# Final norm inside the last embedding stage, and down weights dealt in pairs of rows

**Trace summary.** One profiled execution on the slowest core, in us unless ns is written; L12 is line 12 of the kernel. 1 busy time (PEld: TensorE's weight loads), 2 busy tenths in 40 slices (PEclk: granted clock), 3 DMA queues, 4 the chain that ended last, 5 costly groups with the idle time before them and its releaser, 6 DMA issues. The chain is left out here.

```text
span 2339.1 us, 44654 instructions
## 1 busy us (share of the span) xinstructions
PE 1993.4 (85%) x17288; PEld 1338.0 (57%) x17288; DVE 783.3 (33%) x1999; ACT 485.6 (21%) x1040; POOL 92.2 (4%) x127
## 2 busy tenths in 40 slices
PE   6999999999997777787768989999977777777687
PEld 4466655566645666566654445554456656656553
DVE  2444555544413422211213346550034222122122
ACT  4333233333012000000003224330020000000021
POOL 1110111110000000000001000000000000000010
PEclk8999999999998999988999999999989999898888
DMA  3423323322144999999995011104159999999931
GB/s 94 98 59 66 78 52 78 63 49 72 52 167 162 401 422 423 423 424 422 426 417 178 19 50 32 27 22 167 59 222 419 421 424 424 423 425 422 418 110 45
DMA packets 187442, 511.90 MB, mean 219 GB/s; under 512 B 60064, under 2 KB 127840, under 8 KB 170848
## 3 DMA queue, kind: packets, MB, share of 16 engines
q1 hardware_dynamic: 160288, 485.41, 54.5%
q10 hardware_dynamic: 24768, 16.94, 2.2%
q0 software_dynamic: 2304, 8.39, 1.0%
HBM read 485.86 MB, written 24.81 MB: 218 GB/s over the span
## 5 line engine op out<-in xcount | busy, mean ns | idle before, releaser
L380 PE MATMUL bank<-w_ring,big 128*32 128x128 f32 x8064 | 295.8, 308 | 153.4 <-DMA w_ring<-in_moe_w_down 151.4
L380 PEld LDWEIGHTS bank<-w_ring,big 128*32 128x32 f32 x8064 | 260.2, 124 | 203.7 <-DMA w_ring<-in_moe_w_down 137.1
L1895 PE MATMUL bank<-hT,w_ring 128*128 128x512 f32 x768 | 344.3, 599 | 0.0
L364 PE MATMUL bank<-big 128*128 128x128 f32 x2048 | 286.9, 299 | 25.5 <-DVE dest_now L304 25.5
L364 PEld LDWEIGHTS bank<-big 128*128 128x128 f32 x2048 | 263.4, 209 | 54.9 <-issue 40.5
L439 DVE TENSOR_TENSOR um<-bank,half 128x128 f32<-128x128 f32 x128 | 37.3, 292 | 593.5 <-ACT sg L476 592.9
L1895 PEld LDWEIGHTS bank<-hT,w_ring 128*128 128x128 f32 x768 | 143.3, 192 | 160.6 <-issue 160.6
L1347 PE MATMUL bank<-w_ring,big 128*128 128x512 f32 x400 | 175.0, 598 | 4.5 <-DMA w_ring<-in_gdn_w_out 3.5
L397 PE MATMUL bank<-w_ring,hTe 128*32 128x256 f32 x2016 | 135.8, 387 | 45.8 <-DVE hTe L451 45.8
L480 ACT ACTIVATE y<-bank 128x256 f32<-128x256 f32 x128 | 49.1, 383 | 447.7 <-PE bank L397 444.0
L1347 PEld LDWEIGHTS bank<-w_ring,big 128*128 128x128 f32 x400 | 76.0, 192 | 99.2 <-issue 93.6
(11 more groups left out here) (349 smaller groups left out, 2330.8 us busy)
## 6 DMA issues: line engine op xcount, KB each, us to landing
w_ring<-in_moe_w_gate_up SPq DMA_DIRECT2D x127, 2048.0 KB, 24.5
w_ring<-in_moe_w_down SPq DMA_DIRECT2D x127, 1024.0 KB, 23.9
rows_out<-y ACTq DMA_DIRECT2D x516, 32.0 KB, 5.4
w_ring<-in_gdn_w_in SPq DMA_DIRECT2D x16, 1024.0 KB, 6.4
w_ring<-in_gdn_w_in SPq DMA_DIRECT2D x16, 512.0 KB, 4.9
w_ring<-in_ple_w_gate SPq DMA_DIRECT2D x16, 512.0 KB, 13.7
w_ring<-in_mla_w_out SPq DMA_DIRECT2D x12, 512.0 KB, 9.6
w_ring<-gdn_decay_rows SPq DMA_DIRECT2D x8, 512.0 KB, 9.9
```

The lines of the kernel that those rows point to most:

```text
L364: last = pe.matmul(g.bank[k // 4][:, P * (k % 4):P * (k % 4 + 1)], dealt(g.xn[:, t, :])[:, k, :], m.sel[:, t, :], start=t == 0, stop=t == ...
L380: last = pe.matmul(g.bank[2 + j][32 * q:32 * q + 32, 0:P].rearrange("p (h c) -> p h c", h=2), m.xT[side][:, k, SLOTS * e:SLOTS * (e + 1)], ...
L1895: last = pe.matmul(g.bank[PROJ[tile]][:, :], weights(tile)[:, k, :], g.hT[:, k, :], start=k == 0, stop=k == KD - 1)
```

**Old kernel.**

| what | value |
| --- | --- |
| median of 3 runs | 2338.21 us (2336.96 to 2340.91) |
| the profiled execution's own time | 2341.03 us |
| its span in the trace | 2339.1 us |
| mean granted TensorE clock | 0.937 of full speed |
| PE, DVE, ACT busy | 85%, 33%, 21% of the span |
| DMA packets, bytes | 187442, 511.90 MB, mean 219 GB/s |

**Computes.**

```python
for i in range(DEPTH):                       # DEPTH = 2
    ...
    h = rms_norm(x, norm_ffn_g[i])
    # 64 experts, 2 per token: (silu(h @ w_gate) * (h @ w_up)) @ w_down[e],
    # w_gate_up[e] is 1024 x 512, w_down[e] is 256 x 1024, float32
    x = x + hierarchical_moe(h, moe_router_group[i], moe_router_expert[i],
                             moe_w_gate_up[i], moe_w_down[i])
    gate = jax.nn.sigmoid(rms_norm(x, norm_ple_g[i]) @ ple_w_gate[i])
    x = x + (p[i] @ ple_w_proj[i]) * gate
return rms_norm(x, final_norm_g)
```

**Modification.** It has two parts. The down weights are loaded with rows 2p and 2p + 1 on partition p, so that a partition's 8 KB are adjacent in memory where they were two pieces of 4 KB; the gate/up products take their weight columns in the matching order, every second column of a part (a stride of two numbers where it was one). `stage_final` is gone: in the second layer's `stage_ple` the gain is loaded after the third tile's rows are added, the scale of tiles 0 to 2 is computed before the last sigmoid and that of tile 3 at the end, VectorE scales tiles 0 and 1 before its last gated step and tiles 2 and 3 after it, and each tile is stored when it is scaled.

```diff
--- before.py
+++ after.py
@@ -278,10 +278,10 @@
 
     if isinstance(e, int):
         gu, dn = a["moe_w_gate_up"][layer, e], a["moe_w_down"][layer, e]
-        gu, dn = gu.rearrange("(p k) f -> p k f", k=KD), dn.rearrange("(i p) d -> p i d", p=P)
+        gu, dn = gu.rearrange("(p k) f -> p k f", k=KD), dn.rearrange("(p i) d -> p i d", i=2)
     else:
         gu = a["moe_w_gate_up"][layer, bass.ds(e, 1)].rearrange("a (p k) f -> p (a k) f", k=KD)
-        dn = a["moe_w_down"][layer, bass.ds(e, 1)].rearrange("a (i p) d -> p (a i) d", p=P)
+        dn = a["moe_w_down"][layer, bass.ds(e, 1)].rearrange("a (p i) d -> p (a i) d", i=2)
     sp.dma_start(m.gu[buf], gu).then_inc(signal, 16)
     if down_free:
         sp.wait_ge(*down_free)
@@ -375,10 +375,10 @@
                     pe.wait_ge(S["um"], NBUF * it + i - 1)
                     pe.wait_ge(S["sg"], NBUF * it + i - 1)
                 for k in range(KD):
-                    w = m.gu[buf][:, k, :].rearrange("p (h q c) -> p q h c", h=2, q=4)
+                    w = m.gu[buf][:, k, :].rearrange("p (h a c i) -> p i a h c", h=2, a=2, i=2)
                     for q in range(4):
                         last = pe.matmul(g.bank[2 + j][32 * q:32 * q + 32, 0:P].rearrange("p (h c) -> p h c", h=2),
-                                         m.xT[side][:, k, SLOTS * e:SLOTS * (e + 1)], w[:, q], start=k == 0, stop=k == KD - 1)
+                                         m.xT[side][:, k, SLOTS * e:SLOTS * (e + 1)], w[:, q // 2, q % 2], start=k == 0, stop=k == KD - 1)
                 last.then_inc(S["gu"], 1)
 
             def down(it, i):
@@ -536,10 +536,10 @@
                 pe.wait_ge(m.over_w[layer], 32 * (it + 1))
                 pe.wait_ge(S["xT"], it + 1)
                 for k in range(KD):
-                    w = m.gu[0][:, k, :].rearrange("p (h q c) -> p q h c", h=2, q=4)
+                    w = m.gu[0][:, k, :].rearrange("p (h a c i) -> p i a h c", h=2, a=2, i=2)
                     for q in range(4):
                         last = pe.matmul(g.bank[2][32 * q:32 * q + 32, 0:P].rearrange("p (h c) -> p h c", h=2),
-                                         m.xT[0][:, k, 0:SLOTS], w[:, q], start=k == 0, stop=k == KD - 1)
+                                         m.xT[0][:, k, 0:SLOTS], w[:, q // 2, q % 2], start=k == 0, stop=k == KD - 1)
                 last.then_inc(S["gu"], 1)
                 pe.wait_ge(S["h2"], it + 1)
                 pe.matmul(g.bank[4][:, 0:2 * SLOTS], m.h2[0][:, :, :].rearrange("p h c -> p (h c)"),
@@ -637,7 +637,7 @@
     act.activation(s.proj[:, t, 512 * h:512 * (h + 1)], g.bank[P_BANKS[n]][:, :], ACT.Copy).then_inc(S["p_taken"], 1)
 
 
-def stage_ple(nc, g, m, a, layer, wsem, pp, load_next):
+def stage_ple(nc, g, m, a, layer, wsem, pp, load_next, out=None):
 
 
     s = ple_memory(g)
@@ -650,6 +650,9 @@
     pr = [rows[:, 1, 0, 512 * i:512 * (i + 1)] for i in range(2)]
     steps = [(t, h) for t in range(T) for h in range(2)]
     turn_bank = (4, 6, 4, 6)
+    if out is not None:
+        final_rs, gain_in, fin, sent = (g.sem(f"final_{n}") for n in "rstd gain_in rows sent".split())
+        final_gain, final_rstd = rows[:, 2, 0, :], g.ss2
     with nc.Block() as block:
         @block.sync
         def _(sp):
@@ -658,6 +661,13 @@
                     sp.wait_ge(got[t][k], 16)
             if load_next:
                 load_next(sp)
+            if out is not None:
+                sp.wait_ge(added, 6)
+                sp.dma_start(final_gain, a["final_norm_g"].partition_broadcast(P)).then_inc(gain_in, 16)
+                for t in range(T):
+                    sp.wait_ge(fin, t + 1)
+                    sp.dma_start(out[0, t * P:(t + 1) * P, :], rows[:, t, 1, :]).then_inc(sent, 16)
+                sp.wait_ge(sent, 16 * T)
 
         @block.gpsimd
         def _(pool):
@@ -731,6 +741,13 @@
                 act.wait_ge(*ready)
                 act.activation(rows[:, t, 1, :], g.x[:, t, :], ACT.Square, accum_out=g.ss[:, t:t + 1]).then_inc(signal, 1)
 
+            def final_scales(frm, to, done):
+
+                act.wait_ge(after, to)
+                act.activation(g.lnss[:, frm:to], g.ss[:, frm:to], ACT.Ln, scale=1.0 / D, bias=g.eps[:, 0:1]).then_inc(final_rs, 1)
+                act.wait_ge(final_rs, done + 1)
+                act.activation(final_rstd[:, frm:to], g.lnss[:, frm:to], ACT.Exp, scale=-0.5).then_inc(final_rs, 1)
+
             take_p(act, g, s, pp, 2)
             take_p(act, g, s, pp, 3)
             square(0, (added, 2), squares)
@@ -753,7 +770,11 @@
                 act.activation(sg[n % 2], g.bank[n % 4][:, :], ACT.Sigmoid, scale=g.rstd[:, t:t + 1]).then_inc(sig, 1)
                 if h == 0 and t > 0:
                     square(t - 1, (add, 2 * t), after)
+                    if out is not None and t == T - 1:
+                        final_scales(0, T - 1, 0)
             square(T - 1, (add, 2 * T), after)
+            if out is not None:
+                final_scales(T - 1, T, 2)
 
         @block.vector
         def _(dve):
@@ -782,6 +803,13 @@
                 dve.wait_ge(mul, n + 1)
                 xv = g.x[:, t, 512 * h:512 * (h + 1)]
                 dve.tensor_tensor(xv, xv, pr[n % 2], ALU.add).then_inc(add, 1)
+
+            def finish(t):
+                if t == 0:
+                    dve.wait_ge(gain_in, 16)
+                dve.wait_ge(final_rs, 4 if t == T - 1 else 2)
+                dve.scalar_tensor_tensor(out=rows[:, t, 1, :], in0=g.x[:, t, :], scalar=final_rstd[:, t:t + 1],
+                                         in1=final_gain, op0=ALU.mult, op1=ALU.mult).then_inc(fin, 1)
 
             add_rows(0)
             add_rows(1)
@@ -802,39 +830,16 @@
             gated(6)
             if layer == 0:
                 take(1, 1)
+            if out is not None:
+                finish(0)
+                finish(1)
             gated(7)
             if layer == 0:
                 take(2, 1)
                 take(3, 1)
-
-
-def stage_final(nc, g, a, out):
-
-    rs, gin = g.sem("final_rstd"), g.sem("final_gain_in")
-    fin, sent = g.sem("final_rows"), g.sem("final_sent")
-    gb = g.big[:, 4096:5120]
-    with nc.Block() as block:
-        @block.sync
-        def _(sp):
-            sp.dma_start(gb, a["final_norm_g"].partition_broadcast(P)).then_inc(gin, 16)
-            for t in range(T):
-                sp.wait_ge(fin, t + 1)
-                sp.dma_start(out[0, t * P:(t + 1) * P, :], g.xn[:, t, :]).then_inc(sent, 16)
-            sp.wait_ge(sent, 16 * T)
-
-        @block.scalar
-        def _(act):
-            act.activation(g.lnss[:, :], g.ss[:, :], ACT.Ln, scale=1.0 / D, bias=g.eps[:, 0:1]).then_inc(rs, 1)
-            act.wait_ge(rs, 1)
-            act.activation(g.rstd[:, :], g.lnss[:, :], ACT.Exp, scale=-0.5).then_inc(rs, 1)
-
-        @block.vector
-        def _(dve):
-            dve.wait_ge(rs, 2)
-            dve.wait_ge(gin, 16)
-            for t in range(T):
-                dve.scalar_tensor_tensor(out=g.xn[:, t, :], in0=g.x[:, t, :], scalar=g.rstd[:, t:t + 1],
-                                         in1=gb, op0=ALU.mult, op1=ALU.mult).then_inc(fin, 1)
+            if out is not None:
+                finish(2)
+                finish(3)
 
 
 HEADS = 16
@@ -2411,9 +2416,8 @@
                 stage_experts(nc, g, m, a, layer, ple_w[layer], pp)
                 stage_overflow(nc, g, m, a, layer)
                 stage_ple(nc, g, m, a, layer, ple_w[layer], pp,
-                          (lambda sp: load_mla_in(sp, ml, a, mla_w_in)) if layer == 0 else None)
-        with semaphores_of(nc, g):
-            stage_final(nc, g, a, out)
+                          (lambda sp: load_mla_in(sp, ml, a, mla_w_in)) if layer == 0 else None,
+                          out if layer == 1 else None)
 
 
 _INS = ['x', 'p', 'positions', 'norm_mix_g', 'norm_ffn_g', 'norm_ple_g', 'gdn_w_in', 'gdn_conv_w', 'gdn_a_log',
```

**Estimate beforehand.** The prediction took DMA to bound the expert stages. From 2338.2 us it subtracted 8.4 us for fewer packets and 4.5 us for the tail, giving 2325 us, range 2314 to 2335 us.

**After the run.** Change in run time: -0.38%.

The kernel after took 2328.82 us (median of 14 runs, 2323.14 to 2334.44), the kernel before 2337.78 us on the same chips (14 runs, 2333.93 to 2341.6). The ratio is 0.9962 with a 95% interval of 0.995 to 0.9973: 9 us faster (6 to 12 us). The forecast was 2325 us. All ratios here compare executions in the faster of two states that the chip shows; only the last experiment had slower ones (two of six), and its median is over all six.

A forecast was written before the change was run, and what follows sets the result against it.

The forecast's parts named there:

- the expert stages are bound by DMA: Expert stages: DMA engines set the pace at 423 GB/s, TensorE waits 151.4 us for down weights; cheaper packets shorten the path.
- The price per packet of 8.7 ns: Expert stages' DMA: cost beside bytes, solved from two queues; 128 fewer packets save 0.07 us per expert, 8.4 us in all.
- the whole rate reaches the end: Saturated expert stretches: the packet saving of about 120 experts, 8.4 us, was taken off the kernel's time in full.
- The tail, 4.5 us: After the last add: block's start, gain's load and three scalings leave the path, saving 4.5 us; end at about 2334.6.
- the further table load: Before the last sigmoid: Ln and Exp for tiles 0 to 2 force it; 1.28 us lost if it waits behind the last product.
- The way to a slower kernel: Gate/up products: stride of two doubles their 295.8 us, adding about 142 us, 2467 us; chance of slower by over 0.2%: 0.07.

The follow-up runs named there:

- the last experiment: Kernel before with each expert's gate and up load cut into four transfers of 32 partitions each, packets still 16 KB: 3039.66 us, ratio 1.2959.

**Why the prediction was right, and where a term was off.**

The main cause of the 9 us is two separate savings, each measured by itself. With the final norm moved into the last embedding stage alone, the kernel took 2331.99 us against 2337.64 (5.6 us, ratio 0.9975, 0.9958 to 0.9992). With the down weights dealt in pairs of rows alone, in packets of 8 KB, it took 2334.03 us (3.6 us, ratio 0.9985, 0.9969 to 1.0). They add up to the whole.

- **That the expert stages are bound by DMA, so that cheaper packets shorten them.** Right. The rate in 900 to 1200 us rose from 423 to 426 GB/s with shares that still sum to over 100%. A dealt kernel whose down load was cut back to packets of 4 KB fell to 423 GB/s and took 2342.44 us, 8.4 us more than with packets of 8 KB. One whose gate and up weights came in 4 KB instead of 16 KB fell to 411 GB/s and took 2364.47 us.
- **The price per packet of 8.7 ns, and 8.4 us from it.** This term was over-sized. By the rates, an expert's 3.28 MB (2 MB, 1 MB and 128 KB of results) take 300 x 3.277 / 127.02 = 7.740 us before and 300 x 3.277 / 127.83 = 7.691 us after: 0.049 us less, which is 0.049 x 16 / 128 = 6.1 ns per packet, and 5.8 us over about 118 experts. The second expert stage (127.04 and 127.94 MB in 300 us) gives 6.8 ns and 6.4 us. Measured in time were 3.6 us, with an interval up to 7.2 us; against the dealt kernel with 4 KB packets, which also has 16 more ends of transfers per expert, it was 8.4 us (about 4 to 11), so the times alone bound the term loosely and the rates carry the judgement. The price had been solved from two queues, one with the weights and one with the stores of 1 KB. It isn't wrong for every packet: gate and up weights in 4 KB instead of 16 KB take 300 x 3.277 / 123.39 = 7.967 us per expert, 8.4 ns for each of 384 further data packets and 48 ends of transfers. The ends don't explain the difference, since 16 further ones per expert moved the rate by 0.1 MB in 300 us or less, 6 ns each. Why merging 4 KB packets saves less per packet than cutting 16 KB ones costs stays open.
- **That the whole rate reaches the end.** Not shown. From the first product on a ring buffer to the last one's start, the two stages took 472.7 and 472.7 us before, 470.7 and 472.0 us after, and 468.7 and 472.3 us with the dealing alone, where about 3 us each were to be had. In the last stretch the gain in rate isn't there: in the 20 us that begin 32 to 33 us before the last product of the second stage the kernels before and after both move 420 GB/s (the last column of these rows, before and after):

```profile
2180.90:2200.90 20.00, 14.32 (x254) 10.05 (x252) 2.37 (x8) 1.59 (x5) 0.00 (x0) 0.74 1.01 420
```

```profile
2175.80:2195.80 20.00, 11.41 (x226) 8.39 (x214) 2.72 (x9) 1.44 (x5) 0.00 (x0) 0.83 1.01 420
```

These are single executions: the first product, ahead of which nothing was changed, starts at 758.1 us before, 754.3 after and 757.6 with the dealing alone. A cost of the strided columns of 1 or 2 us isn't excluded either. So where the missing 2 us go, if they are missing, stays open.
- **The tail, 4.5 us.** Right in its path, a little small: 14.47 us from the last add to the end became 9.42 us, 5.05 us less. Square, two table loads, one scaling and one store are left; the barrier, the gain's load (3.57 us) and three of four scalings left the path. The estimate took the scale from a start set by the gain's landing (3.66 us); without that wait ScalarE needs 3.1 us (2323.48 to 2326.58).
- **That the further table load might give back 1.28 us.** It didn't: the load for the last sigmoid started at 2318.14, before the product that the sigmoid waits for had ended (2320.12), and was done 0.72 us before the sigmoid. The Trainium skill, page "ScalarE: Activation LUTs", section "What ACT_TABLE_LOAD costs", states about 1283 ns for the load. The trace agrees with 1.28 us. In the same place the Trainium skill adds a drain of about 1380 ns to every switch. The trace doesn't show it: a load that starts at 2323.48 is followed by its activation at 2324.78.
- **The way to a slower kernel, strided columns that double 295.8 us of products.** It didn't come. The median product went from 273 to 276 ns. The group's busy time of 306.6 us isn't the stride's doing: with the dealing alone, at the same stride, it was 292.7 us, with 154.0 us of idle time, against 295.8 and 153.4 us before. A dealt kernel and an undealt one, both with the down load cut in two, moved the same 126.92 MB in 300 us.

**What to carry to other kernels.**

Where the DMA shares sum to 100% over a long stretch, adjacent rows on one partition are worth having: here packets of 8 KB for 4 KB, for 1 of an expert's 3 MB, gave 0.6% of the rate, and packets of 4 KB for 16 KB, for the other 2 MB, took 2.9% of it. The strided columns that this asked of TensorE cost 1% of a product, and TensorE was waiting for DMA anyway. Take a price per packet from two loads that differ only in packet size where there are such, and look at the ends of the stage apart from its middle: here the gain in rate was not seen in the last 33 us. A last stage behind a barrier is the other thing to look for: what in it doesn't need the last tile (a gain's load, the first tiles' scale, scaling and stores) fits into the gaps of the stage before, here for 5 us.

**What the runs showed of the hardware that was not expected.**

- **Loads to 32 partitions each ran at about half the rate.** Four transfers of 32 partitions in place of one of 128 for the gate and up weights, with the same 16 KB packets, brought the expert stage from 423 to 237 GB/s while the engines' records stayed busy (97.0% in the loading queue), and the kernel from 2337.96 to 3039.66 us. The Trainium skill, page "SBUF — State Buffer", section "Door 1: The DMA port swizzle", states that partitions 0 to 31 reach 8 of 16 ports, with an asymptote of about 218 GB/s. This trace agrees in the main: 237 GB/s with a third of the weights still loaded to all 128 partitions. If that third and the results still moved at 423 GB/s, the gate and up weights came at about 190 GB/s, an estimate (3.277 MB at 237 GB/s are 13.8 us, of which 1.18 MB at 423 GB/s take 2.8), somewhat below that asymptote. Which ports were used, no view here shows.
- **The stores of the results land later beside the larger packets.** Their median time from issue to landing went from 5.4 to 6.6 us, and to 6.7 us with the dealing alone; the dealt kernel with 4 KB packets has 5.6 us, that with 4 KB gate and up packets 4.7 us. ScalarE's waits for them don't follow the landing: 13.3 us in all after and 3.7 before, but also 14.1 us in the dealt kernel with 4 KB packets. They are long (13 to 16 us) in all three dealt kernels, and why stays open. The views of the landing, before and after:

```profile
DMA to landing us min/median/max: 1.5/5.4/9.7
```

```profile
DMA to landing us min/median/max: 1.5/6.6/10.8
```

- **A stride of two numbers in TensorE's moving operand costs about 1%**: 276 for 273 ns at the median of 128 columns in float32, in each of the three dealt kernels, against four with adjacent columns.
